# Moving the squares, scalings, transposes and norms of a projection stage to other slots

### What is the reference?

```
h    = RMSNorm(x) * (1 + scale1) + shift1
proj = h @ w_in     # q, kc, vc, ks, vs, kw, vw, gate logits, gate_b, gate_c, xin
q, ks, kw = RMSNorm per head of 64
conv  = gate_b * dwconv3(gate_c * xin), then RMSNorm per group of 64
attn  = three-branch attention (compressed, selected, sliding window)
x += gate1 * (concat(norm(attn), norm(conv)) @ w_out)
x += gate2 * SwiGLU(RMSNorm(x) * (1 + scale2) + shift2)
```

### What does the change do?

- `T_SLOTS`: the four groups of transposes go from slots 10, 12, 14, 16 to 6, 11, 16, 18, and `mod_h` with them, always one slot behind.
- The squares of x for block tb + 2 come in slots 18 to 21 of block tb and their root in slot 22. For block 1 they stay in block 0, slots 0 to 4.
- The scalings of x for block tb + 1 come in slots 0 to 3 of block tb; for block 1 in slots 5 and 6 of block 0, two in each.
- The loads of x go from behind the sixth norm of a block (conv1) to behind the second (kw).
- The norm of conv3 is listed at slot 24, which is slot 0 of the next block; `norms_at` looks into both blocks.
- On VectorE the norms of a position are written after u and the first tap of a gc slot, ahead of the second and third taps, and ahead of cv and the copies of a v slot.

```diff
-NORMS = [..., ("conv", 2, 17), ("conv", 3, 23)]
+NORMS = [..., ("conv", 2, 17), ("conv", 3, 24)]
-T_SLOTS = {10: 0, 12: 1, 14: 2, 16: 3}
+T_SLOTS = {6: 0, 11: 1, 16: 2, 18: 3}
...
-                                if m == 5 and tb + 2 < NTB:
+                                if m == 1 and tb + 2 < NTB:
                                     for s in range(4):
                                         E.wait_ge(s_xn, 4 * (tb + 1) + s + 1)
                                         E.dma_start(out=xs[s][:], in_=x_t[4 * (tb + 2) + s]).then_inc(s_xs[s], 16)
...
-                                if tb + 1 < NTB and j < 4:
-                                    square_x(tb + 1, j)
-                                if tb + 1 < NTB and j == 4:
-                                    rstd_x(tb + 1)
+                                if tb == 0 and j < 4:
+                                    square_x(1, j)
+                                if tb == 0 and j == 4:
+                                    rstd_x(1)
+                                if tb + 2 < NTB and 18 <= j < 22:
+                                    square_x(tb + 2, j - 18)
+                                if tb + 2 < NTB and j == 22:
+                                    rstd_x(tb + 2)
...
-                                if tb + 1 < NTB and 5 <= j <= 8:
-                                    normed_x(tb + 1, j - 5)
+                                if tb == 0 and j in (5, 6):
+                                    normed_x(1, 2 * j - 10)
+                                    normed_x(1, 2 * j - 9)
+                                if 0 < tb < NTB - 1 and j < 4:
+                                    normed_x(tb + 1, j)
                                 if kind == "gc":
...
                                     E.tensor_scalar(out=t1[:], in0=u[:, i, 0:TB], scalar1=cw(0, i), scalar2=None, op0=ALU.mult).then_inc(*kd.up())
+                            norms(pos - 2)
+                            if tb < NTB:
+                                if kind == "gc":
                                     E.wait_ge(s_dve, kd.n)
...
-                            for M, kind, i, tbm in norms_at(pos - 2):
-                                E.wait_ge(s_rs, M + 1)
...
```

More of the change, by code:

```diff
@@ L34 @@
 NSL = len(SLOTS)
-NORMS = [("ks", 0, 2), ("kw", 1, 6), ("conv", 0, 7), ("q", 0, 7), ("q", 1, 11), ("conv", 1, 12), ("q", 2, 12), ("q", 3, 16), ("conv", 2, 17), ("conv", 3, 23)]
+NORMS = [("ks", 0, 2), ("kw", 1, 6), ("conv", 0, 7), ("q", 0, 7), ("q", 1, 11), ("conv", 1, 12), ("q", 2, 12), ("q", 3, 16), ("conv", 2, 17), ("conv", 3, 24)]
 NNM = len(NORMS)
-T_SLOTS = {10: 0, 12: 1, 14: 2, 16: 3}
+T_SLOTS = {6: 0, 11: 1, 16: 2, 18: 3}
 A_SLOTS = {19: 0, 21: 1}
@@ L67, in norms_at @@
 def norms_at(gs):
[L69 to L72, removed]
+    out = []
+    for tb in (gs // NSL - 1, gs // NSL):
+        if 0 <= tb < NTB:
+            out += [(tb * NNM + m, k, i, tb) for m, (k, i, s) in enumerate(NORMS) if tb * NSL + s == gs]
+    return out
 def units():
@@ L596, in normed_x, with norms @@
                                             op0=ALU.mult).then_inc(s_xn, 1)
+                        def norms(gs):
+                            for M, kind, i, tbm in norms_at(gs):
+                                E.wait_ge(s_rs, M + 1)
+                                if M >= 4:
+                                    E.wait_ge(s_spill[M % 4], 16 * (M // 4))
+                                if kind == "conv":
+                                    src, gain = cv[i % 2][:], pv[:, PV_COG + i:PV_COG + i + 1]
+                                else:
+                                    src = mainb(tbm * NSL + SLOTS.index((kind, i)))
+                                    gain = qg8[:] if kind == "q" else pv[:, PV_KSG + i:PV_KSG + i + 1]
+                                E.scalar_tensor_tensor(out=nst[M % 4][:], in0=src, scalar=gain, in1=rs[M % 2][:], op0=ALU.mult, op1=ALU.mult).then_inc(s_nrm, 1)
                         E.wait_ge(s_pv, 16)
```

### Where does the old version spend its time?

The page is one execution under the profiler, slowest core; times in us unless marked ns, Lnnn a source line. Parts: engine busy times, 40 slices in busy tenths (PEclk is TensorE's granted clock), DMA queues, the critical chain, the costliest instruction groups (busy, mean ns, idle before and its releaser), DMA issues. The chain is left out here.

```text
span 2485.9 us, 55093 instructions; the slowest of 8 cores (2461.6 to 2485.9 us)
## 1 busy us (share of the span) xinstructions
PE 2188.4 (88%) x18771; PEld 1445.3 (58%) x18771; DVE 1189.0 (48%) x2733; ACT 1256.5 (51%) x1942; POOL 715.9 (29%) x642
## 2 busy tenths in 40 slices
PE   7888888977858988888888888999999999999998
PEld 7444444455535565555555556666666666666665
DVE  0465665536736444434331234555555555555554
ACT  1345444446647888888889832333233233322222
POOL 0542884034524423232221323111111111111111
PEclk9999999978989999999999999999999999999999
DMA  8851445256767220202031133000000000000000
GB/s 230 164 172 58 134 134 128 47 124 105 133 117 144 67 81 27 72 27 64 19 105 67 64 150 156 34 29 32 34 32 28 30 34 35 35 35 35 35 18 35
DMA packets 62779, 190.68 MB, mean 77 GB/s; under 512 B 10384, under 2 KB 34328, under 8 KB 59352
## 3 DMA queue, kind: packets, MB, share of 16 engines
q1 hardware_dynamic: 53168, 138.40, 17.0%
q0 software_dynamic: 9344, 48.77, 10.7%
HBM read 172.99 MB, written 61.60 MB: 94 GB/s over the span
## 5 line engine op out<-in xcount | busy, mean ns | idle before, releaser
L978 ACT ACTIVATE m_PT<-m_slot 128x1024 bf16<-128x1024 f32 (+2 forms) x768 | 723.2, 975 | 187.7 <-PE m_slot L877 68.3
L1313 ACT ACTIVATE f_A<-f_ring,pv 128x256 f32<-128x256 f32 x352 | 166.4, 473 | 722.4 <-PE f_ring L1278 722.4
L1357 DVE SCALAR_TENSOR_TENSOR f_t<-f_ring,pv,f_A 128x256 f32<-128x256 f32 x352 | 170.1, 483 | 451.4 <-ACT f_A L1313 451.4
L871 PE MATMUL m_slot<-m_qS,arena_k 128*128 128x512 bf16 (+3 forms) x1152 | 331.9, 363 | 60.2 <-ACT m_PT L978 48.1
L903 PEld LDWEIGHTS m_sum<-arena_w,m_PT 128*128 128x128 bf16 x5424 | 259.3, 99 | 137.3 <-issue 23.5
L903 PE MATMUL m_sum<-arena_w,m_PT 128*128 128x65 bf16 x5424 | 291.3, 196 | 18.7 <-DVE m_tmp L1025 13.3
L1084 POOL TENSOR_TENSOR mf_x1t<-mf_x1t,m_tmp 128x256 f32<-128x256 f32 x128 | 92.6, 724 | 350.8 <-DVE m_tmp L1025 350.7
L1359 DVE SCALAR_TENSOR_TENSOR f_t<-f_ring,pv,f_t 128x256 f32<-128x256 f32 x352 | 170.3, 484 | 38.9 <-DVE f_t L1357 2.7
L1400 POOL TENSOR_TENSOR mf_x1t<-mf_x1t,mf_tmpo 128x512 f32<-128x512 f32 x22 | 27.5, 1273 | 544.4 <-DVE mf_tmpo L1338 544.4
L422 PE MATMUL p_big<-p_hT,arena_q 128*128 128x512 bf16 x768 | 177.1, 380 | 0.0
L941 PE MATMUL m_sum<-mf_arena_t 128*128 128x512 bf16 x448 | 153.2, 383 | 25.8 <-DMA mf_arena_t<-mixc_scratch 23.6
(11 more groups left out here) (266 smaller groups left out, 4026.3 us busy)
## 6 DMA issues: line engine op xcount, KB each, us to landing
p_wr<-w_ada POOLq DMA_DIRECT2D x8, 2304.0 KB, 11.7
w_ffn_scratch<-w_ffn POOLq DMA_DIRECT2D x22, 768.0 KB, 11.5
arena_x<-x SPq DMA_DIRECT2D x32, 512.0 KB, 8.3
mf_arena_t<-x SPq DMA_DIRECT2D x32, 512.0 KB, 10.7
out<-mf_arena_t SPq DMA_DIRECT2D x32, 512.0 KB, 2.9
mf_x1t<-out SPq DMA_DIRECT2D x11, 1024.0 KB, 5.0
out<-mf_x1t SPq DMA_DIRECT2D x11, 1024.0 KB, 4.3
p_wr<-w_ada SPq DMA_DIRECT2D x4, 2048.0 KB, 12.5
```

Source lines behind the costliest of these rows:

```text
L871: m = E.matmul(out=o, lhsT=ksT[:, g, kt * 128:(kt + 1) * 128], rhs=qS[:, h, c0:c1], start=(i == 0), stop=not dg, skip_group_check=True)
L978: E.activation(out=PT[p % 3][:, 0:n], in_=slot[p % len(SLOTB)][:, 0:n], func=AF.Exp).then_inc(s_exp, 1)
L1313: E.activation(out=A0[k % 3][:], in_=ring[place["G", fb, c] % 4][:, 0:TBF], func=AF.Identity, scale=fw(0, c)).then_inc(s_A, 1)
L1357: E.scalar_tensor_tensor(out=tt[k % 3][:], in0=G[:, 1:TBF + 1], scalar=fw(1, c), in1=A0[k % 3][:], op0=ALU.mult, op1=ALU.add).then_inc(s_t ...
```

### How fast was the old version?

| | |
|---|---|
| median of three runs | 2504.19 us |
| profiled execution | 2487.49 us |
| span of its slowest core | 2485.9 us (cores: 2461.6 to 2485.9) |
| TensorE busy | 2188.4 us, 88% of the span |
| ScalarE busy | 1256.5 us, 51% |
| VectorE busy | 1189.0 us, 48% |
| POOL busy | 715.9 us, 29% |
| chain that ended last | TensorE 33%, VectorE 4%, issue 2% of the span, all of it after 1443 us |

### What happened to the run time?

New time over old: 0.9935, so faster.

The changed kernel takes 2480.81 us (median of 20 runs) against 2499.02 for the kernel before (20 runs). The ratio of the two is **0.9935, with a 95% interval of 0.9913 to 0.9957**: about 16 us less. Runs in which the cores of a die were slower at a lower clock are left out of the ratio, but not of the medians. That is a real gain, and well inside 2%. The profiled execution spans 2472.1 us, against 2485.9 before.

A forecast was written before the change was run, and what follows sets the result against it. In the projection the order of VectorE's work stalls TensorE, and POOL's sums limit blocks 3 to 5. Gains of 1 + 3.5 + 4.6 - 1.3 + 8.0 + 1.9 = 17.7 us from 2487.49 give 2470, range 2447 to 2498.

The forecast's parts named there:

- Block 0: First block of the projection: a 4.1 us wait for xn stands against removed stalls, 0 gained, bounds -4 and +2.
- Block 1: Second block of the projection: from 50.24 to 43.9 + 5 us, a gain of 1.
- The collision: Block 1: q2's norm waits 4.4 us for conv0's spill, behind loads of x and beside POOL's load; costs TensorE 5 us.
- the floor: A projection block after the change without collision: 42.25 us of TensorE's work plus small stalls, 43.9 us.
- Block 2 to ones_sum(0): Third block up to its first ones_sum product: from 43.04 to 36.95 + 1.6 + 1.0 us, a gain of 3.5.
- ones_sum(0) to ones_sum(7): Blocks 2 to 5: POOL's six sums need 165.8 us; with a hand-over they replace 170.57, a gain of 4.6.
- The clock behind the last wait: Behind TensorE's wait for POOL at ones_sum(7), block 5: the lower clock costs 1.3 us.
- Block 6: Seventh block of the projection: its stalls shrink, from 51.95 to 43.9 us, a gain of 8.0.
- Block 7: Last block of the projection, without transposes: from 44.9 to 40.5 + 2.5 us, a gain of 1.9.
- the stalls only move: Rival, chance 0.18: VectorE's longer chain makes new waits; blocks 2, 6 and 7 keep half their gain, 2479 us.
- POOL does not bind: Rival, chance 0.12: in blocks 3 to 5 POOL's sums shorten or TensorE's blocks stay above 55 us; 2453 if sums shorten.
- the spill ring: Rival, chance 0.10: conv0's spill lands 15.3 us after issue in all of blocks 0 to 5; 2490 at block 0's bound.

The follow-up runs named there:

- the later loads: The changed kernel with the four loads of x moved behind q0's spill instead of kw's; projection end at 479.7 us on cores 0 to 3, 2.7 earlier.
- the fifth buffer: The changed kernel with five nst buffers for the norms instead of four; projection end at 477.0 us, 5.4 earlier.
- the experiment with the sums earlier: The changed kernel with its ones_sum products in blocks 1, 2, 4 and 6 instead of 2 to 5; ratio 0.9877 to the kernel before.

### Why was the prediction right, step by step?

It said 2470, from 2447 to 2498; 2480.81 is in the range, and 10.8 above the point. The point stood on the footing of a profiled execution; the median of 20 runs before lies 11.5 above that one, and on the median's footing the point would be 2481. Against the profiled execution before, the profiled one after took 2473.7 (2472.1 and 1.6), 3.7 above the point. Part by part, on core 5 against core 2 of the kernel before:

- *Block 0*: 134.88 - 80.62 = 54.3, against 54.8 before (read the same way); forecast 0. The 4.1 us for xn is there to the tenth (3.8 to 4.9 on other cores), with the lower clock behind it (granted clock 0.50 from 100.10 to 103.40; 3.14 for 1.89: 1.25, forecast 1.3).
- *Block 1*: 183.38 - 134.88 = 48.5, forecast 48.9. The collision was worked out from the landings in the earlier trace rows as 5 us; without it (the later loads, the fifth buffer) the block takes 44.3 and 43.7 to 44.0, so on this core it cost 4 to 5, and the floor was right too. Over cores 0 to 5 the block takes 45.3 to 50.9; that core 5 shows the forecast's own figure is chance.
- *Block 2 to ones_sum(0)*: 39.4, forecast 39.55; the wait for hT was 0.9, taken as 1.0.
- *ones_sum(0) to ones_sum(7)*: 388.05 - 222.78 = 165.3, forecast 166.0. This was the step with most risk, since POOL stood in no list of stalls. POOL's time stayed, and the experiment with the sums earlier shows that it was the bound: without it the projection ends 11.7 us earlier, though a part of that may be VectorE's operations, which stretch beside the sums. TensorE was to wait some 5 us at ones_sum(3), (5) and (7); it waited 6.07 and 3.39 at the last two and not at ones_sum(3), which began at 278.49, after a spill's stall in block 3 of 2.73, when POOL's sum had ended 0.4 earlier.
- *The clock behind the last wait*: mis-sized. At a granted clock of 0.50 the stretch from ones_sum(7) to block 6 took 393.60 - 388.05 = 5.55, against 2.77 before: 2.8 lost, not 1.3. ones_sum took 2.05 instead of 1.02 as well, and both v products 3.87 instead of 2.07; the 1.3 of the sum is what one full product had lost behind a stall.
- *Block 6*: mis-sized, 439.72 - 393.60 = 46.1 instead of 43.9 (44.6 to 46.8 over cores 0 to 5). q2's product waits 1.68 for a norm that the sum had on time. VectorE's row shows what that norm waited for:

```profile
417.88 0.75 DVE L613 SCALAR_TENSOR_TENSOR p_nst<-p_big,p_qg,p_rs 128x512 bf16<-128x512 f32 x1 [2.50 <-DMA mixc_scratch<-p_nst]
```

  conv3's spill of block 5 was issued at 401.21, behind POOL's load of the compression weights at 388.24, which follows its last sum in both kernels. It landed 16.6 us later, at 417.8; the two spills after it, issued at 405.32 and 411.95, landed with it, at 418.0 and 418.1, and the last of POOL's loads at 417.6. The next spills took 1.8 to 2.9. With four buffers conv3's buffer is due again at q0's norm. I had looked for collisions only where the loads of x run, in blocks 0 to 5. The fifth buffer removes the wait, and block 6 is 43.7.
- *Block 7*: 482.37 - 439.72 = 42.65 to the end of its products, forecast 43.0.

Together 16.5 us of the forecast's 17.7. That it comes so close is in part luck: the clock and block 6 fell 3.7 short, and the other parts came out 2.5 better. The mechanism, each wait that went and each that took its place, is what was right. One sign of being wrong did show, blocks 3 to 5 under 52 us: block 3 alone takes 51.8 in the mean, since ones_sum(3) waited for nothing, but the three together take 163.6, some 54.5 each.

Two sums of the prediction do not come out as written: "the stalls only move", with half the gain of blocks 2, 6 and 7 kept, gives about 2476 and not 2479, and the bounds of the forecast's own range add up to about 2460 to 2483 and not 2457 to 2482. Of the rivals, "POOL does not bind" falls with the six sums' 164.9 us, and "the stalls only move" with block 6 and 7 under their price; the spill ring bites in blocks 1, 3 and 6, not in all. With the spills ahead of the loads of x the stall of block 1 goes (48.2 to 44.3 us), which agrees with the rule on ring order that the Trainium skill states in "DMA: Bandwidth & Descriptors", "Queues, rings and completion order".

What the forecast did not say is who shares the gain: the squares and the loads that go with them bring 8.0 alone; taking the norms or the transposes back costs 3.0 and 2.9. These are no shares of the 15.9, because they were measured on two different kernels, because POOL hides what falls into blocks 3 to 5, and because 3 us is at the edge of the cores' spread; the scaling of x was not tried by itself.

### What carries over to other kernels?

Before crediting removed stalls, ask which engine's own chain is only just shorter than the bound: a long wait of POOL ended by TensorE, and 4.8 us between its last result and the use of it, told how much of four blocks' gain would count. Where a buffer is written out by a queue, look at every large load of any queue in the time until the buffer's next use, not only at the one that is moved; here one more buffer was worth 5.4 us and a better order 2.7. Read a stage by its own end on each core at the same clock: here 16 us would drown in the 27 us by which the cores differ behind the stage.

### What did the runs show of the hardware?

A whole stretch can run at a granted clock between the two levels. Cores 7 and 5 of the changed kernel, blocks 6 and 7 (columns of a window as above):

```profile
393.00:445.00 52.00, 51.86 (x237) 24.16 (x236) 30.03 (x51) 22.36 (x39) 6.44 (x10) 0.81 0.50 97
445.00:494.00 49.00, 48.24 (x198) 21.23 (x196) 22.12 (x38) 23.25 (x41) 2.12 (x4) 0.81 0.28 62
```

```profile
393.00:439.70 46.70, 43.67 (x238) 21.88 (x237) 27.41 (x49) 22.06 (x39) 7.10 (x10) 0.99 0.55 108
439.70:482.00 42.30, 40.95 (x201) 19.43 (x200) 21.86 (x39) 21.95 (x39) 1.88 (x4) 1.00 0.24 62
```

At 0.81, with TensorE busy for 100.1 of the 101 us, the two blocks last 51.6 and 48.8 instead of 46.1 and 43.2. The Trainium skill, "TensorE: Matmul & The Clock Gate", section "Seeing it yourself", tells of a rate of 13/16 (0.8125) that is granted to a whole die; the number agrees, but here it fell on cores 6 and 7 while 4 and 5 of the same die had 0.99 and more over these blocks.

I had not expected that POOL's sums stretch VectorE's scalings from 744 to 1102 ns in the mean, nor that a spill of 128 KB lands 16.6 us after its issue, together with a load of another queue, in a block without loads of x (2.50 us of VectorE's time, up to 417.88).
